# A one-layer hybrid decoder in ten phases: the state-space scan is rewritten with two buffers, the products of the cross-attention memory move into it, the token phase is reordered, and the overflow loop is grouped by four

## The diff under test

The ten phases that remain do the same arithmetic. Token phase: x, the row and the identity are loaded ahead of the parameters and the weights, whose first column part comes in two halves, and the other constants come last; ACT computes the roots of q and k between the second and third copy; PE transposes the next tile ahead of the dt columns. Feature phase: SP loads mem; softplus(dt), dt*a, and the norm and transposes of mem are done at m = 4 and m = 5. Scan: all buffers named above but RD, EX, CB, Y, T2, YN and ST are double, the loops are written out, POOL's copy is gone, a chunk's transposes, products and segment sums are issued during the chunk before it, and each chunk carries one of the eight products of `phase_memory`, in four pieces of two k steps (`kv`), through one PSUM bank (PKV). Norm of k at c = 3 and 4, its transposes at the end; k and v are stored to HBM (`mk`, `mv`). `phase_out` loads them back, and POOL loads the router and `ca_wq` there; `ca_wo` is loaded by POOL at the start of `phase_cross`. `phase_memory` is gone. Buffers of attention and cross move. MAX_OVER is 16, and the overflow loop has 4 rounds of 4 bodies. In the diff below the helpers of the scan that hold the old operations (`xb`, `decays`, `segments`, `transposes`, `products`, `off_diagonal`, `diagonal`, `front`, `weights`) are left out, and so are the removed lines of the scan and of `phase_memory`, which stand in the listing. `front` does the passes of l. 681 and 687, `weights` those of l. 697 and 691; `products` holds l. 617 and 620.

```diff
@@ -45,7 +45,7 @@
-MAX_OVER = 20
+MAX_OVER, OVER_GROUP = 16, 4
...
@@ -158,14 +158,19 @@
-            sp.dma_start(e.arena[:, AT_CONST:AT_PAR], e.d.consts).then_inc(S.const_ld, 16)
+            sp.dma_start(X[0], e.d.x[0:P, :]).then_inc(x_ld[0], 16)
+            sp.dma_start(e.row, e.d.row.partition_broadcast(P)).then_inc(S.row_ld, 16)
+            sp.dma_start(e.ident, e.d.consts[:, 0:P]).then_inc(S.ident_ld, 16)
             sp.dma_start(e.par, e.d.par).then_inc(S.par_ld, 16)
-            sp.dma_start(e.row, e.d.row.partition_broadcast(P)).then_inc(S.row_ld, 16)
-            for p in (0, 1):
-                sp.dma_start(X[p], e.d.x[p * P:(p + 1) * P, :]).then_inc(x_ld[p], 16)
-            for n in range(3):
+            for h in range(2):
+                ks = slice(4 * h, 4 * h + 4)
+                sp.dma_start(W[:, ks, 0:512], e.d.w_tok[:, ks, 0:512]).then_inc((S.w_ld0, S.w_ld3)[h], 16)
+            sp.dma_start(X[1], e.d.x[P:2 * P, :]).then_inc(x_ld[1], 16)
+            for n in range(1, 3):
                 cols = slice(512 * n, 512 * n + 512 if n < 2 else TOK_COLS)
                 sp.dma_start(W[:, :, cols], e.d.w_tok[:, :, cols]).then_inc((S.w_ld0, S.w_ld1, S.w_ld2)[n], 16)
+            sp.dma_start(e.arena[:, AT_CONST + P:AT_PAR], e.d.consts[:, P:]).then_inc(S.const_ld, 16)
...
+                def copy(n):
                     act.wait_ge(S.proj_psum, done(t, 3, n))
                     act.activation(Y[p][:, 512 * n:512 * n + 512], PP[n], ACT.Copy).then_inc(S.y_ready, 1)
+                copy(0)
+                copy(1)
                 act.wait_ge(S.qss_ready, done(t))
                 rstd(act, qr, qss, HD, e.eps_rms).then_inc(S.qr_ready, 1)
+                copy(2)
+                act.drain()
...
                     ins.then_inc(S.proj_psum, 1)
+                if not last:
+                    transposes(1 - p, t + 1)
                 for k in range(KD):
                     ins = pe.matmul(PDT, HC[p][:, k, :], W[:, k, 4 * GW:TOK_COLS], start=k == 0, stop=k == KD - 1)
-                if not last:
-                    transposes(1 - p, t + 1)
...
+            for p in (0, 1):
+                sp.dma_start(X[p], e.d.mem[p * P:(p + 1) * P, :]).then_inc(S.x_ld, 16)
...
+                if m == 5:
+                    pe.wait_ge(S.rs_ready, 1)
+                    for p in (0, 1):
+                        pe.wait_ge(S.xh_ready, p + 1)
+                        for k in range(KD):
+                            ins = pe.transpose(e.pair(2 + p)[:, k * P:(k + 1) * P], X[p][:, k * P:(k + 1) * P], e.ident)
+                        ins.then_inc(S.xT_psum, 1)
...
+                    act.wait_ge(S.dt_abs, 1)
+                    act.activation(TS, TS, ACT.Exp, scale=-1.0)
+                    act.activation(AN, e.rowp("a_log", HEADS), ACT.Exp).then_inc(S.dt_exp, 1)
+                    act.wait_ge(S.x_ld, 32)
+                    for p in (0, 1):
+                        act.activation(AS, X[p], ACT.Square, accum_out=ssx[:, p:p + 1])
+                        act.drain()
+                    rstd(act, rx, ssx, D, e.eps_rms).then_inc(S.rx_ready, 1)
+                    act.wait_ge(S.dt_one, 1)
+                    act.activation(TS, TS, ACT.Ln).then_inc(S.dt_ln, 1)
                     act.preload_act_table(ACT.Silu)
...
+                    v.wait_ge(S.dt_exp, 1)
+                    v.tensor_scalar(TS, TS, 1.0, None, ALU.add).then_inc(S.dt_one, 1)
                     v.wait_ge(S.rs_ready, 1)
                     v.tensor_tensor(U2, U2, bc(R.unsqueeze(1), [P, GT, SEQ]), ALU.mult).then_inc(S.n_ready, 1)
+                    v.wait_ge(S.rx_ready, 1)
+                    for p in (0, 1):
+                        v.tensor_scalar(X[p], X[p], rx[:, p:p + 1], None, ALU.mult).then_inc(S.xh_ready, 1)
...
+                        v.wait_ge(S.xT_psum, p + 1)
+                        v.tensor_tensor(MT[:, :, p * P:(p + 1) * P], e.pair(2 + p).rearrange("p (k n) -> p k n", n=P),
...
+            w = e.d.ca_wkv.rearrange("(k p) n -> p k n", p=P)
+            for n in range(4):
+                if n >= 2:
+                    sp.wait_ge(S.kv_psum, 2 * (n - 2) + 2)
+                for h in (0, 1):
+                    sp.dma_start(WM[n % 2][h], w[:, 4 * h:4 * h + 4, 512 * n:512 * n + 512]).then_inc(wm_ld[n % 2], 16)
+            sp.wait_ge(S.kv_out, 8)
+            for m in range(2):
+                sp.dma_start(e.d.mv[:, m * D:(m + 1) * D], VM[m]).then_inc(S.mem_st, 16)
+            sp.wait_ge(S.km_ready, 8)
+            sp.dma_start(e.d.mk, KM.rearrange("p k m -> p (k m)")).then_inc(S.mem_st, 16)
+            sp.wait_ge(S.mem_st, 48)
...
+            def kv_out(x):
+                n, m = x // 2, x % 2
+                act.wait_ge(S.kv_psum, x + 1)
+                out = K[m][:, 512 * n:512 * n + 512] if n < 2 else VM[m][:, 512 * (n - 2):512 * (n - 1)]
+                act.activation(out, PKV, ACT.Copy).then_inc(S.kv_out, 1)
...
+            for c in range(NT):
+                if c + 1 < NT:
+                    xb(c + 1)
+                    decays(c + 1)
+                    segments(c + 1)
+                else:
+                    for m in range(2):
+                        for a in range(2):
+                            act.wait_ge(S.kT_psum, 2 * m + a + 1)
+                            for q in range(2):
+                                out = KM.rearrange("p (h q) m -> p q h m", q=2)[:, q, 2 * a:2 * a + 2, m * P:(m + 1) * P]
+                                act.activation(out, PKT[m][a].rearrange("p (h q n) -> p q h n", q=2, n=P)[:, q], ACT.Copy,
+                                               scale=e.pcol("ca_k", 2)[:, q:q + 1]).then_inc(S.km_ready, 1)
+                if c in (3, 4):
+                    act.wait_ge(S.kss_ready, c - 2)
+                    rstd(act, kr[c - 3], ks[c - 3], CA_D, e.eps_rms).then_inc(S.kr_ready, 1)
+                act.wait_ge(S.ss_ready, c + 1)
...
+                if c + 1 < NT:
+                    kv_out(c + 1)
...
+            def kv(x, k0, k1):
+                n, m = x // 2, x % 2
+                if k0 == 0:
+                    pe.wait_ge(wm_ld[n % 2], 32 * (n // 2) + 32)
+                    if x >= 1:
+                        pe.wait_ge(S.kv_out, x)
...
+            def state(c):
+                p, front = c % 2, min(c + 2, NT)
+                pe.wait_ge(S.xdd_ready, c + 1)
+                pe.wait_ge(S.cb_read, front)
...
+            def k_transposed(m):
+                pe.wait_ge(S.kn_ready, m + 1)
...
+            transposes(0)
+            products(0)
+            segments(0)
+            kv(0, 0, KD)
+            for c in range(NT):
+                more = c + 1 < NT
+                if more:
+                    transposes(c + 1)
+                    kv(c + 1, 0, 2)
+                off_diagonal(c)
+                if more:
+                    products(c + 1)
+                    kv(c + 1, 2, 4)
+                diagonal(c)
+                state(c)
+                if more:
+                    kv(c + 1, 4, 6)
+                    segments(c + 1)
+                if c >= 1:
                     y_transposed(c - 1)
...
+                if more:
+                    kv(c + 1, 6, KD)
+                else:
+                    k_transposed(0)
+                    k_transposed(1)
+            y_transposed(NT - 1)
...
+            for c in range(NT):
+                more = c + 1 < NT
+                if more:
+                    ranges(c + 1)
+                v.wait_ge(S.yo_psum, c + 1)
+                v.tensor_tensor(Y, PYO.rearrange("p (h n) -> p h n", n=HD), per_head(CS[c % 2][:, 0, :], HD), ALU.mult)
+                v.tensor_tensor(T2, xs(c), per_head(e.rowp("ssd_d", HEADS), HD), ALU.mult)
+                if more:
+                    front(c + 1)
+                v.drain()
+                v.wait_ge(S.y_psum, c + 1)
+                v.tensor_tensor(Y, Y, T2, ALU.add)
+                v.wait_ge(S.st_psum, c + 1)
+                v.tensor_tensor(ST, ST, PST.rearrange("p (h n) -> p h n", n=HD), ALU.add).then_inc(S.st_ready, 1)
+                v.drain()
...
+                v.tensor_tensor_reduce(flat(T2), flat(Y), flat(Y), 1.0, 0.0, ALU.mult, ALU.add, ssy).then_inc(S.ss_ready, 1)
+                if more:
+                    weights(c + 1)
+                if c in (3, 4):
+                    v.wait_ge(S.kv_out, c)
+                    k_squares(c - 3)
+                if c >= 1:
                     y_out(c - 1)
...
+                v.wait_ge(S.r_ready, c + 1)
+                v.tensor_scalar(YN, flat(Y), ry, None, ALU.mult).then_inc(S.yn_ready, 1)
+                v.drain()
+                if c in (3, 4):
+                    k_norm(c - 3)
...
+            sp.dma_start(KM, e.d.mk).then_inc(e.ca_ld.kv_ld, 16)
+            sp.dma_start(VM, e.d.mv).then_inc(e.ca_ld.kv_ld, 16)
...
+            g.dma_start(e.WR[:, :, 0:NG], e.d.wg.rearrange("(k p) n -> p k n", p=P)).then_inc(e.ca_ld.wr_ld, 16)
```

(62 more changed lines are left out.)

411 lines of the change are left out of this document (151 added, 260 removed).

## The computation

```python
proj = rms_norm(x, norm_mix) @ w_in                       # z, xbc, dt, short-conv, q, k, v, conformer columns
# state space: per chunk of 128 tokens, 6 heads of 64, 2 groups, state 128
dt = softplus(dt_raw + dt_bias); a_cs = cumsum(dt * a)     # within the chunk
y_diag  = einsum(c @ b.T, exp(segment sums), x * dt)       # inside the chunk
states  = einsum(b, exp(a_cs[-1] - a_cs), x * dt)          # what the chunk adds to the state
h       = h * exp(a_cs[-1]) + states                       # carried from chunk to chunk
y_off   = einsum(c, h_before, exp(a_cs))
y_ssd   = rms_norm((y_diag + y_off + x * D) * silu(z)) * gain
x += concat(y_ssd, short conv, dilated attention, conformer conv) @ w_out
# cross-attention: 4 heads of 256
k, v = split(rms_norm(mem) @ ca_wkv); k = rms_norm(k per head)
x += softmax(rms_norm(q) @ k.T) @ v @ wo
# top-1 of 4 groups, then top-2 of 8 experts in it: 32 SwiGLU experts of width 512
x += sum of gate * (silu(h @ w_gate[e]) * (h @ w_up[e])) @ w_down[e]
```

## Baseline

| | us |
|---|---|
| median of 3 runs (2070.75 to 2071.43) | 2070.87 |
| the profiled execution | 2071.52 |
| its span | 2069.8 |
| PE busy in the span | 1796.9 (87%) |
| DVE busy | 628.8 (30%) |
| ACT busy | 292.3 (14%) |
| mean granted clock of TensorE, as a share of full speed | 0.932 |

### Its profile

One profiled execution on the slowest core, in us unless ns is written; L12 is line 12 of the kernel. 1 busy time (PEld: TensorE's weight loads), 2 busy tenths in 40 slices (PEclk: granted clock), 3 DMA queues, 4 the chain that ended last, 5 costly groups with the idle time before them and its releaser, 6 DMA issues. The chain is left out here.

```text
span 2069.8 us, 16761 instructions
## 1 busy us (share of the span) xinstructions
PE 1796.9 (87%) x5928; PEld 899.4 (43%) x5928; DVE 628.8 (30%) x974; ACT 292.3 (14%) x555; POOL 108.4 (5%) x124
## 2 busy tenths in 40 slices
PE   7999999899776889998789999971699999999970
PEld 3444444334365554444355555540344444444420
DVE  1222148944366660000223433327110100000003
ACT  1111100011311550001111121110010111111110
POOL 1000000000000000000000000003111111111100
PEclk9999999999967999999889999985799999999995
DMA  5010001001000302005100000005499999999956
GB/s 193 21 42 0 21 30 41 30 30 41 10 0 0 143 1 82 21 21 217 70 0 11 21 10 10 10 21 244 154 366 426 415 424 418 417 414 412 416 199 244
DMA packets 43491, 292.21 MB, mean 141 GB/s; under 512 B 5419, under 2 KB 5755, under 8 KB 31138
## 3 DMA queue, kind: packets, MB, share of 16 engines
q1 hardware_dynamic: 32322, 257.53, 31.1%
q0 software_dynamic: 9952, 29.62, 3.8%
q10 hardware_dynamic: 1152, 4.19, 0.5%
HBM read 273.91 MB, written 21.60 MB: 143 GB/s over the span
## 5 line engine op out<-in xcount | busy, mean ns | idle before, releaser
L1737 PE MATMUL psum<-arena 128*128 128x512 f32 (+1 forms) x1024 | 338.2, 596 | 1.3 <-DVE arena L1793 1.3
L387 PE MATMUL psum<-arena 128*128 128x512 f32 x704 | 309.3, 602 | 16.3 <-ACT arena L417 13.4
L1214 PE MATMUL psum<-arena 128*128 128x512 f32 x512 | 226.9, 597 | 2.4 <-DVE arena L1294 1.3
L387 PEld LDWEIGHTS psum<-arena 128*128 128x128 f32 x704 | 135.9, 194 | 188.9 <-issue 170.5
L1737 PEld LDWEIGHTS psum<-arena 128*128 128x128 f32 (+1 forms) x1024 | 132.3, 164 | 184.5 <-issue 182.8
L247 PE MATMUL psum<-arena 128*128 128x512 f32 x384 | 169.2, 600 | 3.9 <-DVE arena L283 3.9
L971 PE MATMUL psum<-arena 128*128 128x512 f32 x384 | 165.0, 592 | 1.6 <-DVEq L104 1.6
L459 DVE SCALAR_TENSOR_TENSOR arena<-arena (+1 forms) x117 | 150.2, 1284 | 17.5 <-issue 13.5
L1214 PEld LDWEIGHTS psum<-arena 128*128 128x128 f32 x512 | 96.3, 192 | 112.8 <-issue 107.6
L247 PEld LDWEIGHTS psum<-arena 128*128 128x128 f32 x384 | 72.9, 192 | 95.6 <-issue 91.6
L971 PEld LDWEIGHTS psum<-arena 128*128 128x128 f32 x384 | 72.9, 190 | 93.1 <-issue 93.1
(11 more groups left out here) (235 smaller groups left out, 1522.7 us busy)
## 6 DMA issues: line engine op xcount, KB each, us to landing
arena<-w_gu SPq DMA_DIRECT2D x64, 2048.0 KB, 11.5
arena<-w_down SPq DMA_DIRECT2D x32, 2048.0 KB, 11.6
arena<-w_feat SPq DMA_DIRECT2D x22, 512.0 KB, 3.3
arena<-x SPq DMA_DIRECT2D x16, 512.0 KB, 3.4
arena<-ca_wkv SPq DMA_DIRECT2D x4, 2048.0 KB, 9.5
arena<-yc SPq DMA_DIRECT2D x8, 1024.0 KB, 15.0
arena<-w_out SPq DMA_DIRECT2D x1, 6144.0 KB, 18.8
arena<-w_tok SPq DMA_DIRECT2D x2, 2048.0 KB, 14.8
```

The source lines that it names most:

```text
L387: ins = pe.matmul(e.PS[:, 2 * j + h, :], W[j][:, k, :], HT[:, k, 512 * h:512 * h + 512], start=k == 0, stop=k == KD - 1)
L1214: ins = pe.matmul(out[:, 512 * h:512 * h + 512], src[:, k, :], w[:, k, 512 * h:512 * h + 512], start=k == 0, stop=k == KD - 1)
L1737: ins = pe.matmul(out, XT[p][:, k, 0:tokens_], WGU[p][:, k, c * EH:(c + 1) * EH], start=k == 0, stop=k == KD - 1)
```

## Forecast, written ahead of the run

PE was taken to bound feature and cross phases, the chain between engines the scan; 16.6 us was idle loop control. Terms -13.6 + 4.5 + 24.2 - 79.6 - 1.2 - 11.7 = -77.4 from 2071.52 gave 1994.1, forecast 1994, range 1977 to 2013.

## Measured

The edit saved 4.0% of the run time.

The changed kernel takes 1987.39 us (median; 1986.88 to 1989.5), the kernel before 2070.81 on the same chips: a ratio of 0.9599, 95% interval 0.9583 to 0.9616. The forecast was 1994.0, with a range of 1977 to 2013. The profiled execution of the changed kernel took 1987.25, its span is 1985.5; the sum of the prediction, made against 2071.52, ended at 1994.1. So the change brought 84.3 us where 77.4 were forecast. Each phase is bounded by the first activity of the next one, and the table is made the same way for both kernels.

A forecast was written before the change was run, and what follows sets the result against it.

The forecast's parts named there:

- Token phase, start: Start of token phase: x loaded first lets ACT start at 5.6 us; gain 3.4 us, bounds 0 to 4.7.
- Token phase, tiles: Between token tiles: reordered roots and transposes remove PE's waits, 1.13 us a tile; gain 10.2 us, bounds 6 to 11.
- Feature phase: Feature phase: mem's scaling and 16 transposes delay the last tile; +4.5 us, bounds +2 to +7.
- Scan: Scan with memory products laid in: PE bounds a normal round at 13.5 us; 132.2 against 108.0, +24.2 us.
- the one on c = 3 and 4: Scan chunks 3 and 4: ACT copies the product out only after k's roots, PE stands at next `kv`; +3.3 us each.
- Attention: Attention and out keep their work: 0, within 2 us either way for moved buffers.
- Memory, cross, route: Memory phase gone with its barrier, -79.6 us; cross keeps its work, 0; route's six passes get narrower, -1.2 us.
- Overflow: Overflow loop: 2 us fixed and 0.73 a round, so four rounds make 4.9 us; -11.7, bounds -13.3 to 0.
- Rival 3: Overflow loop: grouping wins nothing, each of four skips waits for code; +11.7 us, 2005; chance 0.12.
- Rival 1: Scan: bound by its handovers between engines, 16.8 us in every chunk; +15 us, 2009; chance 0.17.
- Rival 2: Scan: products stretch it because the granted clock stays at 0.73, 18.5 us a chunk; +40 us, 2034; chance 0.07.
- rival 4: Whole scan: PE held at a clock of 0.5, 27 us a chunk; +108 us, 2102; chance 0.03.

The follow-up runs named there:

- the second experiment: Changed kernel with y's evacuation (y_out) moved ahead of the squares of k on VectorE in chunks 3 and 4; 1992.08 us.
- k's work spread out: Changed kernel with k's squares in chunks 3 and 5, its roots and scaling in 4 and 6, y_out between a chunk's two masks; 1979.0 us.
- both edits: Changed kernel with each memory product whole at a round's end, and k's squares and scaling spread over chunks 3 to 6; 1976.23 us.
- the product in one piece: Changed kernel with the eight k steps of a memory product together at the end of a round, not in four pieces; 1978.32 us.

## Review

### Why the prediction was right, and where its terms were off

**Result.** The likeliest case came out, inside its own range of 1981 to 2007. The gain of the profiled execution was forecast 6.9 us too small. That the error is no larger is partly luck: token, feature and scan phase, cross, route and experts came out 11.7 us better than forecast, while the overflow term was 2.7 too hopeful, attention 1.7 and memory 0.4.

**Token phase, start: mis-sized, -3.4 forecast, -4.4 measured.** x and ACT's start were right (5.44 against 5.6). PE's first product starts 5.9 us behind ACT, not 6.7: the interval carried over from before held a wait for weights. There DVE had copied x out at 14.90, but the first column part, issued at 3.25, took 12.4 us to land, and PE started at 15.74; with the part in halves it starts 0.06 us behind DVE's copy. One other run with the old loads bears this out: landing at 16.4, first product at 16.49.

**Token phase, tiles: mis-sized, -10.2 forecast, -13.9 measured.** The mechanism was right, and nothing was late next. The term of 1.13 a tile was the sum of two idle times. But from product to product the dt columns, transposes of x and transposes of q and k took 1.70 + 1.86 + 1.14 = 4.70 us before (ahead of the tile at 170.88), and after, with the transposes of x first, 0.87 + 1.71 + 0.69 = 3.27 (ahead of the tile at 180.56, shown above).

```profile
166.18 1.84 PE L251 MATMUL psum<-arena 128*128 128x6 f32 x16
...
169.74 0.88 PE L258 MATMUL psum<-arena 128*128 128x128 f32 x6 [0.79 <-DVE arena L297]
170.88 5.42 PE L247 MATMUL psum<-arena 128*128 128x512 f32 x12 [0.26 <-DVE arena L283]
```

That is 1.43, where the idle times of the rows sum to 1.05: the idle time in a row starts at the modelled end of PE's pipeline, and so leaves out the overlap of two neighbours, by my estimate some 0.15 to 0.2 at each wait. The other 0.3 of the 1.73 by which a full tile's period fell (25.60 to 23.87, mean of six) is matmuls that ran slower behind some of the waits, for instance one tile of before with a period of 26.40, whose transposes took 1.54 in place of 0.87. The first period fell by some 0.9, the last tile by 2.6: 0.9 + 6 x 1.73 + 2.6 = 13.9.

**Feature phase: +4.5 forecast, +3.45 measured.** The step was followed rightly. DVE's scaling of mem was forecast at 544.2 and PE's first transpose at 545.3; less the 18.25 us by which the phase starts earlier that is 525.95 and 527.05, and they came at 526.18 and 527.07. Of the two prices given for the transposes, 2 and 4 us, the low one was measured, 1.94, where the term lay in the middle: that is the 1 us.

**Scan: +24.2 forecast, +20.9 measured.** To the end of the first product 16.9 us (19.1 forecast: the first quarter was there at 8.5, not at 10.2, for which I had taken the median of the old loads; the product's extra for the low clock was 1.5, not 2). First chunk 8.2 (8.0). Six rounds 87.8 (87.6), a normal one 13.46 (13.5). The tail 15.9 (17.5): k's store took 3.8 and not 4.7, was issued 0.5 earlier, and the barrier took 0.2 less. That a normal round met its 13.5 is partly luck: the old work of a chunk at full clock is 12.79 - 6.87 = 5.9 us, not 6.6, and the waits and seams, 0.67, were put at nothing in the sum. **The step that failed is the one on c = 3 and 4.** The price was about right, 3.8 each (3.3), but the instruction at which PE stood was another, the transposes and their 2.67 us for y_out. I had followed the queue of ACT behind k's squares, not the queue of DVE behind them, where y_out stands too. The copy of the product by ACT at 623.12 would have cost nearly the same a moment later, as the second experiment showed. "PE is the bound of a normal round" held, but a round still had 0.67 us that was not PE's work.

**Attention: 0 forecast, +1.7 measured.** One idle stretch near its end was followed by slow matmuls: the transposes L985 took 1.37 where before 0.96 stood (L818). Two lines of before, then two of after:

```profile
768.57 0.95 PE L818 MATMUL psum<-arena 128*128 128x128 f32 x7 [1.42 <-ACT arena L903]
769.97 0.96 PE L818 MATMUL psum<-arena 128*128 128x128 f32 x7 [0.45 <-ACT arena L913]
...
774.75 0.95 PE L985 MATMUL psum<-arena 128*128 128x128 f32 x7 [1.41 <-ACT arena L1070]
776.16 1.37 PE L985 MATMUL psum<-arena 128*128 128x128 f32 x7 [0.45 <-ACT arena L1080]
```

The waits in front, 1.41 and 0.45, are those of before (1.42 and 0.45). `phase_attention` took 108.9 us before and 110.6 after. Kernels with the same attention code but a scan of another length took 109.0 (y_out ahead), 108.6 (k's work spread out), 109.6 (both edits) and again 110.6 (the product in one piece). So the clock fell there in some of them behind the same waits; what decides it was not settled.

**Memory, cross, route:** -79.2, -1.0 and -1.9 against -79.6, 0 and -1.2. No load came late: PE waits for no transfer in `phase_out` and cross, as forecast. The 1.0 us of cross is not the change's work: kernels with the old cross phase took 372.7 and 372.8 as well as 374.0.

**Overflow: mis-sized, -11.7 forecast, -9.0 measured.** 1.6 fixed and 0.75 a short round were as worked out, but the body's length was given no price. It costs 3.0 to 3.2 us in four rounds. Rival 3 (the grouped loop wins nothing) falls, since 9.0 us were won, but its reason holds in part: the long skips are dearer, by 0.8 us a round, a quarter of the 2.9 or so that it would have needed.

**The other rivals.** Rival 1 (16.8 in every chunk) falls by the rounds of 13.46 and those of 9.55 to 11.34 without products. Rival 2 (clock 0.73) and rival 4 (0.5) fall by a granted clock of 1.00 in the normal rounds.

### What to carry to other kernels

When work is laid into an in-order engine's gaps, first lay it down in one block behind the chain and look whether the chain still waits; cutting it into pieces added seams and left a wait that a block covers. When one engine's long passes delay a release, list everything that waits behind them on every queue: the profile names only the wait met first, and taking that away alone just shows the next (here the two rounds grew by 2.9 us). Price a removed wait by the start-to-start interval around it, not by its idle time.

### What the runs showed of the hardware

- A skipped `If` body is not free: about 0.27 us for each body of this length, beside 0.48 a round, from two loops of four rounds (7.82 and 4.62 us). Sixteen bodies in one skip cost 5.89 - 1.6 - 0.48 = 3.8 us, 0.24 each.
- Without the filler one normal round of the scan (9.55 us) ran at a granted clock of 1.00, others at 0.85 and 0.90, while the round of before, 12.70 us long, ran at 0.73. So a round can have full clock without the filler, but only with it did all normal rounds have it. In the scan without filler as a whole, with waits of up to 4.8 us in it, the clock was 0.79, with the filler 0.92.
- The clock turns a short wait into a longer loss: in the second experiment 2.82 us of waiting were followed by four product matmuls at 3.75 us, which take 1.88 at full clock. Where the code stays and only its start moves, attention took 108.6 to 110.6 us, and cross 372.6 to 375.5.
